# Spreading the inverse row sums of two query tiles with one transposition instead of two matmuls

### What does this kernel compute?

```python
def attend(args):
    qblk, Fq, qpos = args
    s = jnp.einsum('bqhd,bkhd->bhqk', qblk, k_all).astype(F32) * scale
    s = s + Fq[..., :, None] - Fk[..., None, :]
    s = jnp.where(kpos[None, :] <= qpos[:, None], s, -jnp.inf)
    p = jax.nn.softmax(s, axis=-1).astype(v_all.dtype)
    return jnp.einsum('bhqk,bkhd->bqhd', p, v_all)
```

### Which lines change?

The inverses get a place of their own, 4 x 64 columns. A reciprocal reads its row sum 64 times and writes 64 equal columns. For the two jobs of a pair the columns lie side by side, so one transposition of 128 x 128 puts the first job's inverses in partitions 0 to 63 and the second's in 64 to 127, where two matmuls wrote them before.

```diff
+        INVERSES = span(base2 + 2 * UNIT - 256, base2 + 2 * UNIT)
+
         def inverse_of(j):
-            return stat[:, 12 + j % 4:13 + j % 4]
+            return INVERSES[:, 64 * (j % 4):64 * (j % 4) + 64]
+
+        def inverse_pair(j):
+
+            return INVERSES[:, 64 * (j % 4):64 * (j % 4) + 128]
...
-                for s in range(2):
-                    last = pe.matmul(ps[64 * s:64 * s + 64, OUTPUTS, P:2 * P], inverse_of(j + s).broadcast_to([P, 64]), ident,
-                                     start=True, stop=True)
-                last.then_inc(f_o, 1)
+                pe.transpose(ps[:, OUTPUTS, P:2 * P], inverse_pair(j), ident).then_inc(f_o, 1)
...
-                dve.reciprocal(inverse_of(j), stat[:, 8 + j % 4:9 + j % 4])
+                dve.reciprocal(inverse_of(j), stat[:, 8 + j % 4:9 + j % 4].broadcast_to([P, 64]))
```

### Where does the old version spend its time?

How to read it: one execution, slowest core, us unless ns; L and a number is a source line. 1 busy time by engine, 2 the same in 40 slices (tenths; PEclk the granted TensorE clock), 3 DMA queues, 4 the chain that set the end, 5 groups by cost and what they waited for, 6 DMA issues and landing times.

```text
span 2786.0 us, 44167 instructions
## 1 busy us (share of the span) xinstructions
PE 2722.7 (98%) x17380; PEld 2492.2 (89%) x17380; DVE 1623.2 (58%) x2162; ACT 1050.4 (38%) x1677; POOL 1343.4 (48%) x774
## 2 busy tenths in 40 slices
PE   8999999999989999999999999999999999999998
PEld 8999988787889989998899989998888999889997
DVE  6943247575576677666743410097367666776665
ACT  6452347463532333333324311365253332333233
POOL 4343455343456565565532131287355555655652
PEclk9999999999999999999999999999999999999999
DMA  6477330244565435554443131032674554455541
GB/s 213 166 250 254 137 124 2 81 122 152 149 246 203 164 138 206 207 184 165 143 148 122 46 136 42 7 123 69 202 213 183 211 218 162 148 180 207 208 173 79
DMA packets 207730, 430.67 MB, mean 155 GB/s; under 512 B 27285, under 2 KB 147441, under 8 KB 197108
## 3 DMA queue, kind: packets, MB, share of 16 engines
q1 hardware_dynamic: 197536, 389.68, 40.0%
q0 software_dynamic: 9216, 36.48, 3.6%
q10 hardware_dynamic: 852, 2.75, 0.2%
HBM read 357.89 MB, written 70.94 MB: 154 GB/s over the span
## 4 chain that ended last, share of the span: by engine, by line
PE 67%; DVE 4%; ACT 2%; issue 1%; DMA 1%; POOL 1%; PEld 0%; PEldq 0%; DVEq 0%; ACTq 0%; POOLq 0%; SPq 0%
PE ps L955 24%; PE ps L1033 21%; PE ps L638 8%; PE ps L577 7%; PE ps L1115 4%; DVE units L4163 1%; DMA units_r<-operands 1%; PE ps L3042 1%; ACT ps L3603 0%; PE ps L747 0%; DVE spare L4168 0%; POOL units_r L714 0%; DVE lend L4151 0%; DVE spare L780 0%; PE ps L3089 0%
## 5 line engine op out<-in xcount | busy, mean ns | idle before, releaser
L1328 POOL TENSOR_TENSOR split<-raw,split 128x1024 fp32r<-128x1024 f32 x218 | 560.8, 2583 | 499.3 <-ACT split L1166 475.7
L955 PE MATMUL ps<-units_r,split 128*128 128x288 f32 x5376 | 720.1, 295 | 12.7 <-DMA units_r<-operands 6.2
L955 PEld LDWEIGHTS ps<-units_r,split 128*128 128x128 f32 x5376 | 716.9, 188 | 16.3 <-POOL split L1328 5.8
L1166 ACT ACTIVATE split<-raw 128x1024 fp32r<-128x1024 f32 x218 | 228.4, 1055 | 456.6 <-PE ps L955 178.1
L1443 DVE TENSOR_TENSOR units<-units,ps 128x512 f32<-128x512 f32 x434 | 285.1, 684 | 119.6 <-PE ps L1033 119.6
L577 PE MATMUL ps<-units_r,split 128*128 128x384 f32 x1872 | 330.3, 336 | 2.3 <-POOL split L290 1.5
L577 PEld LDWEIGHTS ps<-units_r,split 128*128 128x128 f32 x1872 | 325.8, 189 | 3.5 <-issue 1.6
L1033 PE MATMUL ps<-split,units_r 128*128 128x512 f32 x1344 | 309.9, 389 | 0.5 <-DVE units L1443 0.5
L1033 PEld LDWEIGHTS ps<-split,units_r 128*128 128x128 f32 x1344 | 252.1, 188 | 53.8 <-DVE units L1443 1.6
L1033 PE MATMUL ps<-split,spare_r 128*128 128x512 f32 x1008 | 235.6, 389 | 0.0
L1033 PEld LDWEIGHTS ps<-split,spare_r 128*128 128x128 f32 x1008 | 188.5, 188 | 38.5
(11 more groups left out here) (533 smaller groups left out, 4084.5 us busy)
## 6 DMA issues: line engine op xcount, KB each, us to landing
units_r<-operands SPq DMA_DIRECT2D x76, 2304.0 KB, 8.8
raw<-w_ff SPq DMA_DIRECT2D x128, 512.0 KB, 4.3
units_r<-operands SPq DMA_DIRECT2D x22, 1152.0 KB, 7.5
raw<-w_in_even SPq DMA_DIRECT2D x14, 1024.0 KB, 9.3
raw<-w_in_odd SPq DMA_DIRECT2D x12, 1024.0 KB, 5.2
operands<-units_r SPq DMA_DIRECT2D x10, 1152.0 KB, 5.4
operands<-units_r SPq DMA_DIRECT2D x22, 512.0 KB, 4.0
operands<-split SPq DMA_DIRECT2D x18, 512.0 KB, 3.8
```

The source lines that it names most:

```text
L955: last = pe.matmul(ps[:, bank + f, 0:HN], right_slot(base, slot, a)[:, COLS * k + P * f:COLS * k + P * (f + 1)], x[:, b, k, HN * g:HN * (g ...
L1166: act.activation(right_slot(base, slot, 0), src, ACT.Copy).then_inc(hi_ready, 1)
L1328: pool.tensor_tensor(right_slot(base, slot, 1), src, right_slot(base, slot, 0), ALU.subtract).then_inc(lo_ready, 1)
```

### How fast was the old version?

| what | value |
|---|---|
| median of 3 executions | 2787.45 us (2783.85 to 2788.53) |
| span of the profiled execution | 2786.0 us; its own time is not recorded apart from the span |
| PE matmul busy / weight load busy | 2722.7 us (98%) / 2492.2 us (89%) |
| DVE / ACT / POOL busy | 1623.2 us (58%) / 1050.4 us (38%) / 1343.4 us (48%) |
| spreading matmuls, L2741 PE | 128 records of 273 ns |
| reciprocals, L3910 DVE | 64 of 158 ns |

### What was predicted before the run?

TensorE was taken as the attention stage's busiest engine, with VectorE work also counting. About -3.5 us from TensorE plus 2 to 4 us from the wider reciprocals came near nothing: 2788 us, range 2783 to 2801.

### What happened to the run time?

About level: a run takes 0.33% more time than it did.

The changed kernel takes 2795.7 us (median of six runs, 2793.83 to 2796.73) against 2786.22 us for six runs of the kernel before: 1.0033 times as long, 95% interval 1.0023 to 1.0042. The profiled execution of it took 2796.73 us, with a span of 2794.9 us, 8.9 us more than the span before.

What follows compares the result with a forecast made beforehand.

Steps and rivals of the forecast that it cites:

- likeliest case: Whole kernel: gain and price nearly cancel, 2788 us, within 0.2% of before; chance 0.51.
- the price of a column: VectorE's reciprocals, one to 64 columns: 1.04 ns a column as in the row minimum, 0.065 us each, 4.2 us in all.
- strongest other side: VectorE's reciprocals: cost like a 512-column copy, 0.68 us, 33 us more in all, about a third reaching TensorE, 2798 us; slower 0.42.
- idle time of 0.50 us for each reciprocal: VectorE in the attention stage: (117.60 - 89.39) / 56 us idle per reciprocal, slack in which added work could hide.
- Part of the new work hides: VectorE in the attention stage: about half the reciprocals' added 4.2 us hides in idle time; in wide tiles it delays TensorE.
- TensorE's gain: Per pair of query tiles: 0.22 us of spreading matmuls saved, 0.11 us transposition added; 0.11 us gained, 3.5 us over 32 pairs.
- estimate of 0.68 us: VectorE's 64-column reciprocal: the skill's repeat count of 8 read as eight periods per column, giving 0.68 us and 2798 us.

### Why was the prediction right in its range and wrong in its likeliest case?

The kernel became slower by 0.33% (1.0023 to 1.0042), from 2786.22 to 2795.7 us, because a reciprocal on VectorE costs 6.2 ns for each column that it writes. Widened from 1 to 64 columns it went from 158 to 548 ns, 64 times. With the wide reciprocals alone, and the two matmuls kept, the kernel took 2794.86 us, 1.0027 times as long as before (1.0017 to 1.0038), and the attention stage was 8.5 us longer. A copy of the same 64 columns took 0.20 us where GpSimd did not hold it up, so the division costs and not the 64 columns as such.

- **The likeliest case was no change, 2788 us, and the step that failed is the price of a column.** The prediction took it from the row minimum, 1.04 ns a column, which makes 0.065 us a reciprocal and 4.2 us in all. Measured: 0.39 us a reciprocal, 25 us in all. At 32 columns the reciprocal took 348 ns, at 64 columns 548 ns, so it is a price per column, about 6 times that of the row minimum. All reciprocals of the kernel before had one column, and no row could show it.
- **The strongest other side came true, with sizes close to the ones named.** It said that a dividing column could cost several plain ones, add 0.52 us a reciprocal, and that a third of this would reach TensorE, for 2798 us. Measured were 0.39 us, and in the stage from its second head on 20.9 us more of busy VectorE (60 of the 64 reciprocals lie there; the copies became a little shorter), of which 13.6 us went into idle time and 7.3 us, 35%, made the stage longer. That is how the range up to 2801 us held the 2795.7 us. The price in this case was borrowed from a copy of 512 columns, and the third was not worked out from anything: the 0.52 us beside an idle time of 0.50 us for each reciprocal would by themselves have let nearly all of it hide. That both came out near is in part luck.
- **Part of the new work hides, as predicted.** The prediction said about half; it was 13.6 of 20.9 us, 65%. VectorE's wait for scores fell from 19.5 to 5.9 us. The rest is paid in the wide tiles, where VectorE runs without a pause: TensorE's wait for the output went from 6.3 to 10.3 us and its wait for exponentials from 1.7 to 4.9 us. Those two rises, 7.2 us, make up most of the 8.4 us by which TensorE's idle time grew.
- **TensorE's gain was right in kind and a little too small.** Predicted was 0.11 us a pair, 3.5 us where TensorE sets the pace. With the transposition alone TensorE was busy 4.3 us less, 0.13 us a pair, and the stage from its second head on was 2.3 us shorter; the kernel's time was 0.9994 (0.9985 to 1.0003) times that of before, no difference that can be told.
- **The clock is not the cause of the longer stage.** In the stage from its second head on the granted clock was 1.00, the 2.4 GHz level, before and after. Outside it, it moves from execution to execution: in the 14 us ahead it was 0.88 before and 1.00 after. The part behind the stage, whose code the change leaves alone, took 2257.3 us before, 2260.3 us after, 2257.5 us with the wide reciprocals alone and 2259.2 us with the transposition alone. So of the 8.9 us between the two profiled spans, 7.3 us are the stage from its second head on. That the rest, some 1.6 us, belongs to the change isn't shown.

The Trainium skill, page "VectorE: DVE Perf Modes", section "First, the fixed hardware budget", says that the reciprocal is an iterative divide with a repeat count of 8. Read as eight plain columns it gave the prediction an estimate of 0.68 us, against 0.55 us measured. The trace agrees in so far as a divided column costs several plain ones; the size is nearer to six, 6.2 / 1.04 = 6.0, and the measurement decides. How the division runs inside no run here shows.

### What carries over to other kernels?

Divide narrow, and spread afterwards where that is cheap: a reciprocal on VectorE pays for every column it writes, so computing one value 64 times to save 0.14 us on TensorE cost 0.39 us on VectorE, twice per saving. Here the two matmuls of the kernel before were the cheap way. With a narrow reciprocal and a spreading copy on VectorE the kernel took 2807.43 us, longer than with the wide reciprocals: GpSimd held copies up by as much as 2.2 us each, and the granted clock in the stage was 0.95. Before an operation is widened, price it from a row of the same operation at another width, not from a neighbour's; where there is none, the price is the uncertainty of the forecast. An engine that is busy three quarters of a stage can still have no room in the part where it runs without a pause.

### What did the runs show of the hardware that was not expected?

- A copy from SBUF to SBUF on VectorE, 128 x 64 in float32, took 0.20 us alone and up to 2.41 us when it began during an operation of GpSimd; 22 of 64 copies were so held up and ended 0.04 to 0.07 us after that operation. The reciprocals that wrote the same 64 columns, in the same stage, stayed within 542 to 555 ns; one that began at 444.56 us, inside a GpSimd operation of 443.49 to 445.86 us, took 0.54 us.
- Two float32 matmuls that write different halves of the partitions overlap in the trace: the first tile's spreading record starts at 443.61 beside the second tile's value matmul at 443.65, while records of one half lie 0.11 us apart. The pair's value matmuls took 1.70 us from first start to last start with these records among them and without. So of the four records removed, two had cost nothing.
